# Order of VectorE's operations in the Strassen chunks of a decoder trunk's MLP

## What was changed

Only the order of VectorE's operations in the chunks changes. `blend` with `own_slots` becomes three written-out orders, one for each unit. The operations, their sizes and the orders of all other engines stay the same.

```diff
@@ -2890,83 +2890,113 @@
             def marked(v):
                 dve.wait_ge(dve_step, p.at("step", v - p.n["step"]))
 
-            def own_slots(u, i, first, final):
-                if u == 0:
-                    if i == 0:
-                        marked(formed["s2"])
-                        dve.scalar_tensor_tensor(out=a12, in0=a12, scalar=-1.0, in1=a11, op0=ALU.mult,
-                                                 op1=ALU.subtract).then_inc(form_sum, 1)
-                        raw_sum(0, 1, 1, split="p1")
-                        raw_sum(1, 3, 0, (s_in[3], p.at("s") * 32 + 16), after=1)
-                    if i in (1, 2):
-                        add_block(i - 1, 3 - i, used[2, 3 + 2 * i] - p.n["half"], 14)
-                    if i == 2:
-                        raw_sum(3, 0, 0, after=3)
-                    if i == 3:
-                        form_lo(0)
-                        raw_sum(1, 3, 1, after=2)
-                    if i == 4:
-                        raw_sum(3, 0, 1, after=5)
-                    if i == 5:
-                        evict(1, "p2", tp[:, 0, :], ((0, 2),))
-                if u == 1:
-                    if i == 0:
-                        dve.wait_ge(form_ready, p.at("s") * 2 + 1)
-                    if i < 3:
-                        head_sum(1, i)
-                    if i == 0:
-                        form_lo(1)
-                    if i == 1:
-                        raw_sum(2, 3, 0, after=4, split="p2")
-                    if i == 2:
-                        head_sum(1, 3)
-                        raw_sum(2, 3, 1, after=6, split="p2")
-                        evict(2, "p6", at[:, 0, :], ((0, 3),))
-                    if i in (3, 5):
-                        head_lo(1, i // 2 - 1)
-                    if i == 4:
-                        evict(3, "p5", at[:, 1, :], ((1, 3),))
-                    if i == 6:
-                        evict(4, "p4", tp[:, 1, :], ((1, 2),))
-                if u == 2:
-                    if i == 0 and not first:
-                        evict(-2, "p7", at[:, 0, :], ((1, 2), (1, 3)))
-                        dve.wait_ge(form_ready, p.at("s") * 2)
-                    if i < 3:
-                        head_sum(2, i)
-                    if i == 2:
-                        head_sum(2, 3)
-                        if not first:
-                            evict(-1, "p3", at[:, 1, :], ((0, 3),))
-                    if i in (3, 5):
-                        head_lo(2, i // 2 - 1)
-                    if final:
-                        return
-                    if i == 6:
-                        dve.wait_ge(hid_ready, p.at("hid"))
-                        formed["s1"] = mark(dve.tensor_tensor(a22, a22, a21, ALU.subtract))
-                    if i == 7:
-                        marked(formed["s1"])
-                        formed["s3"] = mark(dve.tensor_tensor(a21, a11, a21, ALU.subtract))
-                        evict(None if first else 0, "p1", at[:, 0, :], ((0, 2),))
-                        marked(formed["s3"])
-                        formed["s2"] = mark(dve.scalar_tensor_tensor(out=a11, in0=a11, scalar=-1.0, in1=a22,
-                                                                     op0=ALU.mult, op1=ALU.subtract))
-                        raw_sum(0, 1, 0, (s_in[1], p.at("s", 1) * 16), split="p1")
-
-            def blend(u, first=False, final=False):
+            def plain_lo(u, i):
                 kind = "pair" if u == 2 else "heads"
-                for i in range(HALVES):
-                    dve.wait_ge(hi_ready, p.at("half", 1))
-                    n = p.n["half"]
-                    dve.tensor_tensor(split_weights(wlo, kind, n), half_weights(raw, kind, i),
-                                      split_weights(whi, kind, n).bitcast(F32), ALU.subtract).then_inc(lo_ready, 1)
-                    p.bump("half")
-                    used[u, i] = p.n["half"]
-                    if not final:
-                        for name, j in behind(u, i):
-                            s_lo(name, j)
-                    own_slots(u, i, first, final)
+                dve.wait_ge(hi_ready, p.at("half", 1))
+                n = p.n["half"]
+                dve.tensor_tensor(split_weights(wlo, kind, n), half_weights(raw, kind, i),
+                                  split_weights(whi, kind, n).bitcast(F32), ALU.subtract).then_inc(lo_ready, 1)
+                p.bump("half")
+                used[u, i] = p.n["half"]
+
+            def up_first():
+                plain_lo(0, 0)
+                add_block(0, 2, used[2, 5] - p.n["half"], 14)
+                marked(formed["s2"])
+                dve.scalar_tensor_tensor(out=a12, in0=a12, scalar=-1.0, in1=a11, op0=ALU.mult,
+                                         op1=ALU.subtract).then_inc(form_sum, 1)
+                plain_lo(0, 1)
+                add_block(1, 1, used[2, 7] - p.n["half"], 14)
+                raw_sum(0, 1, 1, split="p1")
+                plain_lo(0, 2)
+                raw_sum(1, 3, 0, (s_in[3], p.at("s") * 32 + 16), after=1)
+                raw_sum(3, 0, 0, after=3)
+                plain_lo(0, 3)
+                form_lo(0)
+                plain_lo(0, 4)
+                raw_sum(1, 3, 1, after=2)
+                plain_lo(0, 5)
+                raw_sum(3, 0, 1, after=5)
+                s_lo("p6", 0)
+                evict(1, "p2", tp[:, 0, :], ((0, 2),))
+                plain_lo(0, 6)
+                plain_lo(0, 7)
+                s_lo("p6", 1)
+                p.bump("unit")
+                p.bump("block", 2)
+
+            def up_second():
+                plain_lo(1, 0)
+                dve.wait_ge(form_ready, p.at("s") * 2 + 1)
+                head_sum(1, 0)
+                head_sum(1, 1)
+                plain_lo(1, 1)
+                head_sum(1, 2)
+                head_sum(1, 3)
+                form_lo(1)
+                s_lo("p5", 0)
+                s_lo("p5", 1)
+                raw_sum(2, 3, 0, after=4, split="p2")
+                plain_lo(1, 2)
+                evict(2, "p6", at[:, 0, :], ((0, 3),))
+                plain_lo(1, 3)
+                head_lo(1, 0)
+                raw_sum(2, 3, 1, after=6, split="p2")
+                s_lo("p4", 0)
+                s_lo("p4", 1)
+                plain_lo(1, 4)
+                plain_lo(1, 5)
+                head_lo(1, 1)
+                evict(3, "p5", at[:, 1, :], ((1, 3),))
+                s_lo("p7", 0)
+                s_lo("p7", 1)
+                plain_lo(1, 6)
+                evict(4, "p4", tp[:, 1, :], ((1, 2),))
+                plain_lo(1, 7)
+                s_lo("p3", 0)
+                s_lo("p3", 1)
+                p.bump("unit")
+                p.bump("block", 2)
+
+            def down(first=False, final=False):
+                plain_lo(2, 0)
+                if not first:
+                    dve.wait_ge(form_ready, p.at("s") * 2)
+                head_sum(2, 0)
+                head_sum(2, 1)
+                plain_lo(2, 1)
+                head_sum(2, 2)
+                head_sum(2, 3)
+                if not final:
+                    s_lo("p1", 0)
+                if not first:
+                    evict(-2, "p7", at[:, 0, :], ((1, 2), (1, 3)))
+                plain_lo(2, 2)
+                plain_lo(2, 3)
+                head_lo(2, 0)
+                if not final:
+                    s_lo("p1", 1)
+                if not first:
+                    evict(-1, "p3", at[:, 1, :], ((0, 3),))
+                plain_lo(2, 4)
+                plain_lo(2, 5)
+                head_lo(2, 1)
+                if not final:
+                    s_lo("p2", 0)
+                plain_lo(2, 6)
+                if not final:
+                    dve.wait_ge(hid_ready, p.at("hid"))
+                    formed["s1"] = mark(dve.tensor_tensor(a22, a22, a21, ALU.subtract))
+                    marked(formed["s1"])
+                    formed["s3"] = mark(dve.tensor_tensor(a21, a11, a21, ALU.subtract))
+                plain_lo(2, 7)
+                if not final:
+                    evict(None if first else 0, "p1", at[:, 0, :], ((0, 2),))
+                    marked(formed["s3"])
+                    formed["s2"] = mark(dve.scalar_tensor_tensor(out=a11, in0=a11, scalar=-1.0, in1=a22,
+                                                                 op0=ALU.mult, op1=ALU.subtract))
+                    s_lo("p2", 1)
+                    raw_sum(0, 1, 0, (s_in[1], p.at("s", 1) * 16), split="p1")
                 p.bump("unit")
                 p.bump("block", 2)
 
@@ -2998,20 +3028,20 @@
             unit("heads", first_heads)
             used.update({(1, i): p.n["half"] - HALVES + i + 1 for i in range(HALVES)})
             p.n["s"], p.n["step"] = 0, steps[0]
-            blend(2, True)
+            down(first=True)
             with dve.Fori(0, BLEND_TRIPS) as r:
                 p.enter(r, dict(BLEND_RATES, step=6))
                 for _ in range(2):
-                    blend(0)
```

(12 more changed lines are left out.)

## What the kernel has to compute

```python
def sq_relu_mlp(xn, w1, w2):
    return jnp.square(jax.nn.relu(xn @ w1)) @ w2
...
    ff = sq_relu_mlp(rmsnorm(h, norm_mlp[layer]), mlp_w1[layer], mlp_w2[layer])
    h = h + ff.astype(h.dtype)
return rmsnorm(h, norm_final)
```

## Where the time went without the edit

| | |
|---|---|
| time, median of 3 (lowest to highest) | 2482.68 us (2480.83 to 2484.99) |
| profiled execution: its time, its span | 2485.26 us, 2483.2 us |
| busy share of the span: TensorE, VectorE, ScalarE | 97%, 66%, 50% |
| VectorE busy, 1943.0 to 2040.0 us | 69.77 us of 97.00 |
| VectorE busy, 2040.0 to 2137.0 us | 72.10 us of 97.00 |
| granted TensorE clock in seven stretches that follow each other, 1749.6 to 2428.0 us | 0.95, 0.93, 0.93, 0.95, 0.96, 0.97, 0.96 |

### Its profile

One profiled execution on the slowest core, in us unless ns is written; L12 is line 12 of the kernel. 1 busy time (PEld: TensorE's weight loads), 2 busy tenths in 40 slices (PEclk: granted clock), 3 DMA queues, 4 the chain that ended last, 5 costly groups with the idle time before them and its releaser, 6 DMA issues.

```text
span 2483.2 us, 32175 instructions
## 1 busy us (share of the span) xinstructions
PE 2398.7 (97%) x12350; PEld 2016.2 (81%) x12350; DVE 1642.1 (66%) x2041; ACT 1236.0 (50%) x1629; POOL 345.3 (14%) x469
## 2 busy tenths in 40 slices
PE   9999999999999999999999999999889898898988
PEld 7888888888888888788888888898778777777776
DVE  5446554556665568888666476666777767777676
ACT  7545454556444444344454455566454454454544
POOL 0033210004280014555201000000000000000001
PEclk9999999999999999999999999999999899999999
DMA  9755565555666667878867688647466464564643
GB/s 358 249 176 187 174 211 175 177 170 169 190 193 193 188 207 240 244 242 261 262 199 215 231 245 270 203 153 237 136 198 209 128 204 141 194 206 145 204 136 136
DMA packets 345093, 500.02 MB, mean 201 GB/s; under 512 B 18904, under 2 KB 184640, under 8 KB 344688
## 3 DMA queue, kind: packets, MB, share of 16 engines
q1 hardware_dynamic: 319792, 471.37, 59.3%
q0 software_dynamic: 3888, 14.02, 1.9%
q10 hardware_dynamic: 21264, 12.59, 1.7%
HBM read 483.06 MB, written 19.08 MB: 202 GB/s over the span
## 4 chain that ended last, share of the span: by engine, by line
PE 89%; DVE 5%; issue 3%; ACT 2%; DMA 0%; DVEq 0%; SPq 0%; ACTq 0%
PE acc L747 14%; PE acc L749 14%; PE acc L748 14%; PE acc L1184 10%; PE acc L1393 9%; PE acc L1192 5%; PE acc L1402 4%; PE acc L1431 2%; PE acc L1432 2%; PE acc L1433 2%; PE at L834 2%; PE tp L810 1%; PE at L1373 1%; PE at L1375 1%; PE at L1376 1%
## 5 line engine op out<-in xcount | busy, mean ns | idle before, releaser
L2141 DVE TENSOR_TENSOR wlo<-raw,whi 128x1024 fp32r<-128x1024 f32 x592 | 761.7, 1293 | 541.4 <-ACT whi L1494 538.3
L1494 ACT ACTIVATE whi<-raw 128x1024 fp32r<-128x1024 f32 x600 | 630.7, 1059 | 663.0 <-PE acc L749 402.4
L747 PE MATMUL acc<-whi,yt_hi 128*128 128x512 f32 x960 | 378.4, 394 | 3.3 <-DVE h L2189 1.8
L749 PE MATMUL acc<-whi,yt_lo 128*128 128x512 f32 x960 | 374.1, 390 | 0.0
L748 PE MATMUL acc<-wlo,yt_hi 128*128 128x512 f32 x960 | 373.8, 389 | 0.0
L2051 ACT ACTIVATE whi<-raw 128x1024 fp32r<-128x1024 f32 x168 | 176.4, 1058 | 282.1 <-PE acc L1402 173.2
L2962 DVE TENSOR_TENSOR wlo<-raw,whi 128x1024 fp32r<-128x1024 f32 x176 | 214.8, 1220 | 145.4 <-ACT whi L2051 136.7
L1393 PE MATMUL acc<-x,whi 128*128 128x512 f32 x896 | 233.9, 417 | 51.1 <-DVE h L2189 29.6
L747 PE MATMUL acc<-whi,x 128*128 128x512 f32 x672 | 265.9, 396 | 0.0
L1184 PE MATMUL acc<-x,whi 128*128 128x512 f32 x1088 | 262.5, 391 | 0.0
L749 PE MATMUL acc<-whi,x 128*128 128x512 f32 x672 | 262.0, 390 | 0.0
(11 more groups left out here) (274 smaller groups left out, 3193.5 us busy)
## 6 DMA issues: line engine op xcount, KB each, us to landing
raw<-in_mlp_w SPq DMA_DIRECT2D x228, 1024.0 KB, 5.7
raw<-in_ab_w_in SPq DMA_DIRECT2D x56, 1024.0 KB, 5.1
arena<-in_mlp_w SPq DMA_DIRECT2D x35, 1024.0 KB, 7.4
raw<-in_cd_w_in SPq DMA_DIRECT2D x32, 1024.0 KB, 5.8
raw<-in_ab_w_out SPq DMA_DIRECT2D x16, 1024.0 KB, 5.1
raw<-in_cd_w_out SPq DMA_DIRECT2D x16, 1024.0 KB, 6.7
raw<-in_xa_wkv SPq DMA_DIRECT2D x14, 1024.0 KB, 11.8
raw<-in_xa_wq SPq DMA_DIRECT2D x16, 512.0 KB, 4.6
```

The costliest lines, as they stand in the source:

```text
L747: pe.matmul(a, xh, whi[:, w, kk], start=opens and kk == 0, stop=False)
L749: last = pe.matmul(a, xl, whi[:, w, kk], start=False, stop=closes and kk == 1)
L1494: act.activation(split_weights(whi, kind, p.n["half"] + i), half_weights(raw, kind, i), ACT.Copy)\
L2141: dve.tensor_tensor(split_weights(wlo, kind, n), half_weights(raw, kind, i), split_weights(whi, kind, n).bitcast(F32), ALU.subtract).then_ ...
```

## Expected

TensorE was taken to bound the Strassen chunks, waiting at unit starts for VectorE to free accumulator banks. Idle time 67 us plus clock 28 us made 95 us off 2482.7 us, so 2388 us, range 2376 to 2408 us.

## Measured

Change in run time: -4.1%.

The changed kernel takes 2379.78 us (2379.08 to 2379.98, 4 runs) against 2481.76 us (2478.11 to 2484.99, 4 runs) before: a ratio of 0.9589, interval 0.9572 to 0.9606. That is 102 us less. The profiled execution has a span of 2377.6 us. The instructions of TensorE are the same, in the same order.

The account below looks back on a forecast made before the run.

Parts of the forecast that it names:

- Idle time: Strassen chunks, 1726 to 2430 us: freeing accumulator banks sooner at unit starts removes 62 to 70 of TensorE's 69.7 us waiting.
- Clock: Wide matmuls behind the stalls in the chunks: without stalls the granted clock returns to 1.00, giving back 28 us.
- The 34 us that the forecast started from: Seven stretches of the chunks: mean clock 0.95, a deficit of 0.05 over 678 us, about 34 us.
- VectorE has room for the work at 83%: VectorE in the chunks: unchanged work of about 71 us fits 86 us, with margins of about a microsecond in unit 0.
- The rival: Unit 0: late low parts open 21 stalls of 3.5 us, plus late evictions of 1 us; about 2490 us; chance slower 0.03.

## Review

### Why the prediction was right, and which term was short

The main cause of the 102 us: TensorE no longer waits for VectorE to free an accumulator bank at the start of a unit, and so its clock no longer falls behind those waits. Between 1726 and 2430 us those waits were 69.7 us before and 3.2 us after, and the granted clock in the chunks rose from 0.93 to 0.97 to 1.00. With only the bank-freeing operations moved forward, and all sums where they had been, the kernel took 2387.35 us, 94 of the 102 us.

- **Idle time, forecast 67 us (62 to 70) off the three waits of each chunk.** Right for those waits, and short of the whole. In the stretch that was forecast 66.5 us went, and 2.9 us more in two waits at the ends of the MLP that the forecast had not counted, 69.4 us in all. The profile counts a wait from the modelled end of the matmul ahead of it, 0.39 us behind its start, while matmuls follow each other every 0.23 us. So each of the 20 waits that went (23 before, 3 after) cost 0.16 us more than its row says, 3.2 us together; and the 16 wide matmuls behind a wait take 3.92 us at full clock, against 3.82 us without one, some 2 us over the 20. By this estimate the waits were worth 73 to 75 us. The Trainium skill (Perfetto Trace Analysis, section Tensor Engine Instruction (MATMUL, LD_WEIGHTS)) says that TensorE's recorded ends are estimated from the size of the instruction; the records here agree, with ends 0.39 us behind starts that follow each other every 0.23 us. Putting the order of unit 0 back alone cost 28.8 us, the head sums of the other two units 67.2 us; together 96.0, and both put back at once cost 97.1 us, so each boundary's wait was its own and nothing downstream had been hiding them.
- **Clock, forecast 28 us.** Right, in mechanism and in size. What is left of the 102.0 us behind the waits is 27 to 29 us. Two other readings agree: the mean granted clock of a whole execution rose from 0.987 or 0.988 to 0.999, which is 27 to 30 us of 2481; and keeping the waits but giving TensorE small filler matmuls in them gave 23.2 us back, about 26 with the two boundaries where the fillers ran out. The 34 us that the forecast started from were too many for a middle execution: they come from the profiled one, which was 3.5 us slower than the median, at 0.985. That "most" of them would return was a guess that came out well.
- **VectorE has room for the work at 83%.** Right: it was busy 83.48 us of 97 (86%), and in the chunks TensorE waited for none of its low parts.
- **The rival: displaced operations come late and open new stalls, about 2490 us.** It did not happen. The reverse was true of the sums: left in their old slots, they make TensorE wait 0.6 us for the second addition of unit 0 in each chunk. Spreading them and the other moves that free no bank are together worth 7.6 us once the banks come free early, and 5 us with the banks still freed late (2476.92 against 2481.81 us).

The sum said 95 us and 2388 us; measured were 102 us and 2379.8 us. The 7 us between them are mostly idle time that the sum left out.

### What to carry to other kernels

An engine with a third of its time free can still be what the bounding engine waits for: look at what stands ahead of the one operation that frees a buffer, not at the busy share. Put that operation first and let deferrable work follow. Price such a wait with what follows it: here some 70 us of idle time on TensorE carried nearly 30 us of slow clock. With the waits left as they were, filler matmuls in them returned 23 us.

### What the runs showed of the hardware

**Waits of the same length were followed by a slow clock at some boundaries and not at others.** In the changed kernel the 16 wide matmuls behind waits of 1.76 and 1.40 us took 3.92 us, full pace. With the head sums put back late they took 3.92 or 3.93 us behind some waits of 3.08 us and 5.5 to 6.6 us behind others; with unit 0's order put back, 3.92 us behind one wait of 1.93 us and 5.5 us behind three. The whole time moves with it: ten executions of one and the same kernel, the one with all three bank-freeing steps put back late, took 2462.52 to 2478.62 us, at mean clocks from 0.992 to 0.984. During the idle time itself the records still show 1.00; the fall comes behind it. The Trainium skill (TensorE: Matmul & The Clock Gate, section Part 1: The HAM clock gate) says that "the default state is throttled, and activity releases the throttle"; the kernel with filler matmuls in the waits agrees: the same 4.18 us from the last product to the first wide matmul, with the clock at 1.00 instead of 0.69 behind them.

**A loop's jump on VectorE cost 1.2 to 4.1 us.** Idle time that nothing but "issue" explains stood ahead of the first operation behind the jump: 1.37 us in the kernel before, 1.18 us with only the bank-freeing operations moved, 3.75 us in the changed kernel, 4.09 us with unit 0's order put back; none with the loop written out. Around the jump the DMA views show one transfer on the instruction queue in each. (One stands there with the loop written out as well, between 1917 and 1922 us, and VectorE did not wait.) In the changed kernel it falls among the weights, which keep the DMA engines nine tenths busy (the view's row of DMA busy tenths from 1917 to 1922 us, then, for the kernel before, from 1954 to 1957 us):

```profile
DMA  9999999999987643328000000000000000000002
...
q8 instruction: 1, 0.02, 1.5%
```
```profile
DMA  1000000000080000000000000000000040000000
...
q8 instruction: 1, 0.02, 2.0%
```

All fourteen jumps of the seven kernels with the loop divide in this way: where the DMA engines were busy for 0.90 to 0.99 of the 1.5 us ahead of the idle time, it lasted 3.07 to 4.09 us (eight jumps); where 0.52 to 0.61, it lasted 1.18 to 1.86 us (six). But the eight are all of kernels with the new order of unit 2, the six of kernels with the old one. That the weights make the fetch of instructions slower is likely from this, but no run changed the DMA load alone. The Trainium skill (Runtime: NRT & Kernel Launch, section Instruction fetch mechanics) says that "Branching breaks sequential prefetch": a taken branch whose target is not among the pages already loaded stalls the engine until the target has been fetched. The kernel with the loop written out agrees, with 3.75 us against none; that VectorE's target was not loaded is not shown by itself.
